# Hybrid decoder layer on 8 cores: the first weight chunk issued ahead of x, the vectors and the gate weights

**Profiler page.** How to read it: one execution, slowest core, us unless ns; L and a number is a source line. 1 busy time by engine, 2 the same in 40 slices (tenths; PEclk the granted TensorE clock), 3 DMA queues, 4 the chain that set the end, 5 groups by cost and what they waited for, 6 DMA issues and landing times.

```text
span 238.0 us, 4532 instructions; the slowest of 8 cores (235.6 to 238.0 us)
## 1 busy us (share of the span) xinstructions
PE 155.0 (65%) x1866; PEld 107.8 (45%) x1866; DVE 144.9 (61%) x351; ACT 56.2 (24%) x108; POOL 77.6 (33%) x67
## 2 busy tenths in 40 slices
PE   0579899599999996978595710366342333334994
PEld 0369899599789875746474500011010000001231
DVE  3635799998579644333039489888655545543751
ACT  3290615419720322350002110311000001000100
POOL 2059522552710000000314760158834504850000
PEclk9999999979999999799959765555555555555589
DMA  7999999999999999999998999999999999999981
GB/s 183 276 325 333 336 326 348 340 348 344 344 340 341 340 317 322 335 328 333 329 346 307 291 303 341 355 333 351 336 343 351 330 341 348 339 339 348 292 289 26
DMA packets 11740, 76.17 MB, mean 320 GB/s; under 512 B 1792, under 2 KB 1952, under 8 KB 3016
## 3 DMA queue, kind: packets, MB, share of 16 engines
q1 hardware_dynamic: 6632, 42.32, 53.5%
q0 software_dynamic: 5088, 33.56, 41.8%
HBM read 75.74 MB, written 0.13 MB: 319 GB/s over the span
## 4 chain that ended last, share of the span: by engine, by line
DMA 39%; PE 35%; DVE 16%; issue 5%; ACT 3%; SPq 1%; DVEq 0%; ACTq 0%
DMA ring<-in_experts,vm 24%; DMA ring<-in_weights 15%; PE kv L888 10%; PE kv L890 5%; PE kv L936 4%; PE own L936 4%; PE misc L1128 4%; DVE mkbuf L570 3%; PE kv L1122 2%; DVE wlo L488 2%; DVE ring L850 2%; ACT whi L399 1%; PE misc L982 1%; DVE vm L840 1%; PE misc L1029 1%
## 5 line engine op out<-in xcount | busy, mean ns | idle before, releaser
L1122 PE MATMUL kv<-ring,vm 128*32 128x256 f32 x256 | 33.5, 608 | 53.2 <-DVE vm L840 53.2
L850 DVE SCALAR_TENSOR_TENSOR ring<-ring,xT 128x1024 f32<-128x1024 f32 x32 | 39.1, 1223 | 21.9 <-DMA ring<-in_experts,vm 21.6
L355 POOL DMA_INDIRECT ring<-in_experts,vm x29 | 33.6, 1160 | 37.4 <-PE kv L1122 25.2
L1122 PEld LDWEIGHTS kv<-ring,vm 128*32 128x32 f32 x256 | 7.5, 137 | 80.0 <-issue 79.7
L305 POOL TENSOR_TENSOR wlo<-ring,whi 128x704 fp32r<-128x704 f32 x8 | 16.4, 2048 | 29.3 <-ACT whi L378 16.6
L476 ACT ACTIVATE vm<-vm 128x1 f32<-128x1 f32 x32 | 6.5, 203 | 73.3 <-DVE ring L850 73.3
L936 PE MATMUL own<-ring,hbuf 128*32 128x128 f32 x512 | 18.0, 297 | 4.3 <-issue 4.2
L488 DVE TENSOR_TENSOR wlo<-ring,whi 128x1344 fp32r<-128x1344 f32 x8 | 16.5, 2062 | 5.9 <-ACT whi L378 3.6
L341 POOL TENSOR_TENSOR xT<-hbuf,rb 128x256 f32<-128x256 f32 x4 | 2.8, 727 | 50.6 <-DVEq L745 50.6
L936 PEld LDWEIGHTS own<-ring,hbuf 128*32 128x32 f32 x512 | 15.6, 119 | 5.8 <-issue 5.5
L840 DVE TENSOR_SCALAR vm<-con,vm 128x32 f32<-128x32 f32 x32 | 12.5, 392 | 8.7 <-ACT vm L476 8.7
(11 more groups left out here) (227 smaller groups left out, 259.0 us busy)
## 6 DMA issues: line engine op xcount, KB each, us to landing
ring<-in_weights SPq DMA_DIRECT2D x38, 1024.0 KB, 20.5
xT<-in_xT SPq DMA_DIRECT2D x2, 512.0 KB, 5.2
mkbuf<-in_keysT SPq DMA_DIRECT2D x1, 1024.0 KB, 21.8
ring<-in_experts,vm POOLq DMA_INDIRECT x38, 25.7
out<-nat SPq DMA_DIRECT2D x2, 64.0 KB, 2.0
angles<-in_angles SPq DMA_DIRECT2D x2, 32.0 KB, 19.0
con<-in_con SPq DMA_DIRECT2D x1, 56.0 KB, 18.8
vec<-in_vec SPq DMA_DIRECT2D x1, 39.0 KB, 3.5
```

What stands on the lines that cost most here:

```text
L355: P.indirect_dma_start(gring[:, slot, :], None, a["experts"], bass.IndirectOffsetOnAxis(ap=expert[:, grp, k:k + 1], axis=0)).then_inc(S("r ...
L850: V.scalar_tensor_tensor(out=down, in0=down, scalar=1.0, in1=xrep, op0=ALU.mult, op1=ALU.mult, accum_out=dots[:, i:i + 1]).then_inc(S("dot ...
L1122: last = mm(acc[OWN * j:OWN * j + OWN, :], spread[:, i % SPREADS, :], gring[:, slot, at:at + COLS], start=False, stop=i == GATHERS - 1)
```

**Starting point.**

| | before |
|---|---|
| time, median of 3 runs | 239.82 us (239.72 to 240.2) |
| profiled execution, its own time | 239.89 us |
| its span, slowest core (core 7) | 238.0 us |
| busy share: PE, DVE, POOL, ACT | 65%, 61%, 33%, 24% |
| moved | 76.17 MB, mean 320 GB/s |
| chain that ended last | DMA 39%, PE 35%, DVE 16%, issue 5% |
| GB/s in the first five of 40 slices | 183, 276, 325, 333, 336 |
| GB/s in slices 6 to 15 | 326, 348, 340, 348, 344, 344, 340, 341, 340, 317 |

**Reference program.**

```python
h = rms_norm(x, mix_norm_w)
proj = h @ w_in
aq, ak, av, mq, mk, mv, mo, mi, mf, ga, gm = jnp.split(proj, offsets, axis=-1)
qa = apply_partial_rope(rms_norm(to_heads(aq, 8, 64), q_norm_w))
ka = apply_partial_rope(rms_norm(to_heads(ak, 8, 64), k_norm_w))
attn = moba_attention(qa, ka, to_heads(av, 8, 64))
qk = silu(causal_depthwise_conv(concatenate([mq, mk]), conv_w, conv_b))
hm = mlstm_chunkwise(qm, km, vm, mi + igate_b, mf + fgate_b)
hm = sigmoid(mo) * rms_norm(hm, mlstm_norm_w)
y = (sigmoid(ga + merge_b[0]) * (attn @ w_attn_branch)
     + sigmoid(gm + merge_b[1]) * (hm @ w_mlstm_branch))
x = x + y @ w_out
# per token: 8 heads, the 16 best of 128 x 128 experts each
x = x + peer_ffn(rms_norm(x, ffn_norm_w), peer_w_query, keys_1, keys_2, w_down, w_up)
```

**Change tried.** The issue of chunk 0 (two transfers of 1 MB) moves from the fifth place in SyncE's program to the first. All else stays, the programs of the other engines too.

```diff
+            chunk(0)
             sp.dma_start(xT[:, 0:4], a["xT"][0]).then_inc(S("x_loaded0"), 16)
             sp.dma_start(vec[:], a["vec"]).then_inc(S("vec_loaded"), 16)
             sp.dma_start(xT[:, 4:8], a["xT"][1]).then_inc(S("x_loaded1"), 16)
             sp.dma_start(gw, a["gw"]).then_inc(S("gw_loaded"), 16)
-            chunk(0)
             sp.dma_start(gbias[:], a["gbias"]).then_inc(S("gates_loaded"), 16)
```

**Effect.** Run time went up by 0.64%.

The kernel became slower, by under 1% but clear of the noise: the ratio to before is 1.0064, 95% interval 1.0046 to 1.0083, which is 1.5 us (1.1 to 2.0) of about 240. In runs taken side by side the medians are 242.16 us after and 240.26 us before, 20 runs each. The medians, 1.9 us apart, include one slow run after (246.05 us, one die at a granted clock of 0.71); the ratio, by which this text goes, leaves it out.

A forecast was written before the change was run, and what follows sets the result against it. PE was taken to bound the kernel from 20 to 104 us, then the transfers; idle transfers (0.5 to 2 us) and late gathers (about 1.8 us), overlapping, gave about +2.2 us: 242.0 us, range 240.1 to 244.6.

The forecast's parts named there:

- x comes 6.3 us later: Start of the kernel: x lands behind chunk 0, its second half near 14.6 us in place of 8.27.
- PE starts 4.2 to 5.3 us late: First weight products: PE's products run on from about 18.6 to 19.5 us instead of 14.4.
- the earlier chunk buys nothing: Chunk 0 lands earlier, but ScalarE converts it only after all of x, near 18.4 us (before 14.28).
- The backlog: Queued weights, thinnest after 77.54 us: 4 us of work, so a delay near 4.7 us idles transfers 0.5 to 2.
- The first gather 1.8 us late: Gather at 127.58 us before: starts about 1.8 us late, after PE's waits take 2.9 us of the delay.
- 2.9 us of waits: Query projection: PE's idle stretches of 1.20 and 1.73 us take up that much of the delay.
- The two losses: Idle transfers of 0.5 to 2 us and a first gather about 1.8 us late, said to overlap.
- PE carry the chain up to 104 us: From the first 20 us to 104 us PE was said to carry the chain, then the transfers.
- The sum: Whole kernel: overlapping losses, with nothing given back by the gathers, come to about +2.2 us.

**Why the prediction was right: the late start let the weight ring run dry.**

The kernel moves 76 MB at 318 to 320 GB/s over the whole span, and a stretch in which the transfers have too little to do is not made up later. The main cause of the slowdown is such a stretch from 75 to 105 us: there the rate falls from 329.6 to 316.0 GB/s in the mean of the cores. TensorE (PE) starts 4.5 us late and is still 4.4 us late near 80 us, so the six places of the weight ring come free late, and the weights queued meanwhile are used up. 13.6 GB/s over 30 us are 0.41 MB, or 1.2 us at the 337 GB/s of the later gathers; by the busy share of the transfers (0.995 before, 0.964 after) 0.9 us of it was idling. Measured were 1.5 us (1.1 to 2.0).

**Shown.** With the old order of transfers and only PE's start held back the kernel was 0.92% slower (0.61 to 1.23) and the rate in that stretch 308 GB/s. With PE's start untouched and only the issue of chunks 12 to 14 made late it was 0.43% slower (0.11 to 0.76) at 316 GB/s. Worked out in the same way, 1.9 and 1.2 us of transfers were missing in these two, and they took 2.2 and 1.0 us more. So neither the order of x and weights nor small rows behind large ones is needed. The cores say the same, though not one by one: after the change the two that kept 331 and 335 GB/s ended first, at 234.8 and 235.1 us, and the four that ended at 238.4 us or later had 292 to 319; but a core with 316 ended at 236.2 us, and the slowest, at 239.5 us, had 319.

**Not accounted for.** Up to 75 us the kernel after moved 0.17 MB less than before (319.1 GB/s against 321.4), worth another 0.5 us. It stands in one execution, and no run with the whole chunk in front and PE on time tells whether the new order costs it; with half of the chunk in front the rate there was 323.0.

**x comes 6.3 us later: right.** Its second half landed at 15.02 us in place of 8.27. On the page "DMA: Bandwidth & Descriptors" (section "Queues, rings and completion order") the Trainium skill says that each DMA engine consumes the descriptors of a ring in order; the trace agrees, with x landing 6.75 us later behind 2.1 MB more.

**PE starts 4.2 to 5.3 us late, and the earlier chunk buys nothing: right.** (The start that was predicted, 18.6 to 19.5 us against 14.4, is 4.2 to 5.1 us late.) ScalarE began to convert the chunk at 16.65 us instead of 12.27, still behind x in its program, and the gate products, which had been hidden in the wait for the chunk, came to stand at 15.21 to 19.01 us in front of PE's first unit. PE ran on from 18.94, 4.5 us later.

**The backlog (the weights queued and not yet moved) is 4 us at its thinnest, when chunk 12 is issued, and 0.5 to 2 us are lost: right in place and loss, the backlog rather too large.** The first half of that chunk landed 11.0 us after its issue before and 7.1 us after; the loss is the 1.2 us above. With half of the chunk moved PE started 1.2 us late, less than the backlog holds, and the time was 1.0007 of before. But 4 us of slack and PE 4.4 us late would lose 0.4 us. Lateness less loss gives some 3 us of slack as an estimate: 4.4 and 1.2 us after the change, 4.5 and 1.9 with only PE's start held back, 3.9 and 1.2 with only the issue late.

**The first gather 1.8 us late, because PE is late beyond its 2.9 us of waits: right in size, by luck, and wrong in the route.** The gathers began 1.6 us later in the mean. But PE was only 0.7 us late at the query projection. In an execution in which it was 1.4 us late there, with the transfers full, the time was 239.37 us, as before. The waits that the prediction counted as slack were not all slack: the larger, 1.73 us, ended with the landing of the second query chunk at 117.7 us, and that landing itself moved to 120.0, since the weights behind the dry stretch came late (on average over the cores 1.2 us, from 117.0 to 118.2). The two losses that the prediction let overlap are one loss.

**What the prediction missed: where the lateness went.** 4.4 us at 80 us had become 0.7 at the query projection. (The prediction has PE carry the chain up to 104 us; from 25 to 45 us it is mostly VectorE, which changes nothing here, since the delay passes on whole.) On six of the eight cores PE had waited 2.3 to 2.5 us ahead of the last merge-gate chunk, and on the slowest the chunk then took 3.16 us at a low clock; after the change PE came there later, did not wait, and the chunk took 1.95 us:

```profile
94.11 3.16 PE L936 MATMUL own<-ring,hbuf 128*32 128x128 f32 x64 [2.27 <-issue]
```

```profile
95.58 1.95 PE L936 MATMUL own<-ring,hbuf 128*32 128x128 f32 x64
```

The first row is of before, the second of after. From the chunk ahead of it to this one 7.1 to 7.4 us passed on seven of the eight cores before, and 4.8 on all eight after. So on the slowest core this wait took up some 2.3 us, and the clock gave back 1.2. That chunk's weights had landed by 79 us before, so they weren't what PE waited for. The trace points to PE's own instructions: on each of the six cores the wait ended 1.5 to 1.7 us after the end of a 16 KB packet of the instruction queue (q8 on the page; at 92.5 us on the slowest core, PE going on at 94.11), and after the change such a packet ended at least 1.8 us before PE came there. The smaller wait that the prediction counted, 1.20 us in the query projection, ended in the same way, 1.3 to 1.6 us behind such a packet on all eight cores before. No run changed this, so it isn't shown.

**The sum**, +2.2 us, was on the high side of 1.5 us (1.1 to 2.0). The prediction doesn't say how far its two losses overlap; 2.2 is more than either, so part of PE's lateness was counted a second time, as late gathers.

**What to carry to other kernels.**

In a kernel whose transfers hardly rest, ask of a reordered load not only who waits for it but when the buffers behind it come free: backlog in microseconds (bytes issued less bytes moved, over the rate) at the point where the queue is shortest bounds the slack of everything that releases buffers. Here it came to 4 us, and the losses fit a slack of some 3. Moving a load ahead pays only if its consumer can run before the data it overtakes; here the conversion stood behind x in its engine's program. And a late step that later waits seem to absorb may already have cost, if it released a buffer late on the way.

**What was not expected of the hardware.**

PE's granted clock fell after short waits in this program. In a run in which PE was held back ahead of the output projection, it was, after 3.67 us of idling, 0.59 and then 0.50 of full speed (1.2 GHz, against 2.4) over the next 3.4 us, so that 64 products took 3.42 us that take 1.96 at full clock: a wait meant to be 2.4 us made PE 4.4 us late.

```profile
109.50:111.20 1.70, 1.69 (x37) 1.70 (x41) 0.00 (x0) 0.00 (x0) 0.00 (x0) 0.59 0.96 333
111.20:112.90 1.70, 1.70 (x35) 1.27 (x24) 0.00 (x0) 0.00 (x0) 0.00 (x0) 0.50 1.05 352
```

Before the change the same shows behind the wait of 2.27 us: granted 0.69 from 95 to 100 us, and 3.16 us for 64 products.

The eight cores differ by up to 3 us in when PE reaches the same product near 78 to 81 us after the change, and the two that get there first keep their transfers full. What makes them faster wasn't tried.
